# Moving five waits of a two-block transformer kernel: block order, step counts, the residual's transfers and the last banks

**Profiler page.** The page is one execution under the profiler, slowest core; times in us unless marked ns, Lnnn a source line. Parts: engine busy times, 40 slices in busy tenths (PEclk is TensorE's granted clock), DMA queues, the critical chain, the costliest instruction groups (busy, mean ns, idle before and its releaser), DMA issues.

```text
span 3083.0 us, 44081 instructions
## 1 busy us (share of the span) xinstructions
PE 3031.4 (98%) x17646; PEld 2698.7 (88%) x17646; DVE 2312.4 (75%) x3466; ACT 1672.0 (54%) x2470; POOL 476.5 (15%) x316
## 2 busy tenths in 40 slices
PE   8999999999999999999999999999999999999999
PEld 7999878888888888889898789999999988888887
DVE  4477667777776454557666589989988898999987
ACT  5454555444444344554454545599965555555544
POOL 1000000000000000000000000123323333765651
PEclk9999999999999999999999999999999999999999
DMA  6543445555555655555344657778889999999996
GB/s 209 189 158 126 128 156 177 186 185 187 187 185 188 198 188 189 189 172 179 124 139 136 205 170 227 255 268 296 294 312 355 356 361 351 402 390 386 388 388 252
DMA packets 199211, 726.79 MB, mean 236 GB/s; under 512 B 22240, under 2 KB 22368, under 8 KB 198496
## 3 DMA queue, kind: packets, MB, share of 16 engines
q1 hardware_dynamic: 161280, 585.44, 55.8%
q0 software_dynamic: 37360, 136.79, 12.1%
q10 hardware_dynamic: 368, 1.75, 0.2%
HBM read 719.24 MB, written 4.19 MB: 235 GB/s over the span
## 4 chain that ended last, share of the span: by engine, by line
PE 92%; DVE 3%; DMA 2%; ACT 2%; issue 0%; SPq 0%; ACTq 0%; DVEq 0%
PE b L2068 91%; DMA raw<-in_dn 1%; DVE wlo L1233 1%; DVE ar L1222 1%; PE b L2076 1%; ACT whi L623 0%; DMA raw<-in_up 0%; ACT ar L619 0%; ACT oh L619 0%; DMA raw<-in_w1v 0%; DVE ar L1230 0%; DVE aa L1230 0%; DMA raw<-in_plp 0%; DVE hsb L1222 0%; DMA raw<-in_wq 0%
## 5 line engine op out<-in xcount | busy, mean ns | idle before, releaser
L1233 DVE TENSOR_TENSOR wlo<-raw,whi 128x1024 fp32r<-128x1024 f32 x1030 | 1250.7, 1221 | 507.4 <-ACT whi L623 504.5
L2068 PE MATMUL b<-aa,whi 128*128 128x256 f32 (+2 forms) x6080 | 1612.3, 342 | 0.2 <-DVE wlo L1233 0.2
L623 ACT ACTIVATE whi<-raw 128x1024 fp32r<-128x1024 f32 x1030 | 1077.0, 1055 | 692.0 <-DMA raw<-in_up 190.7
L2068 PE MATMUL b<-aa,wlo 128*128 128x256 f32 (+1 forms) x4896 | 1280.3, 269 | 0.0
L2068 PEld LDWEIGHTS b<-aa,whi 128*128 128x128 f32 x6080 | 1055.0, 190 | 80.7 <-issue 12.6
L2068 PEld LDWEIGHTS b<-aa,wlo 128*128 128x128 f32 x4896 | 929.8, 190 | 10.2
L2068 PE MATMUL b<-whi,asb 128*128 128x512 f32 x1092 | 366.1, 389 | 1.7 <-DVE ex L1222 0.9
L2068 PE MATMUL b<-whi,aa 128*128 128x512 f32 x1088 | 349.6, 398 | 13.9 <-DVE aa L1233 6.8
L609 POOL DMA_INDIRECT aaf<-in_up,ex x128 | 267.6, 2091 | 165.8 <-DVE aaf L1230 162.4
L2068 PE MATMUL b<-wlo,asb 128*128 128x512 f32 x728 | 283.2, 389 | 0.0
L598 POOL DMA_INDIRECT hsb<-in_dnr,ex x128 | 188.8, 1475 | 461.6 <-DVE small L1977 452.8
(11 more groups left out here) (177 smaller groups left out, 2658.0 us busy)
## 6 DMA issues: line engine op xcount, KB each, us to landing
raw<-in_dn SPq DMA_DIRECT2D x256, 512.0 KB, 5.5
raw<-in_up SPq DMA_DIRECT2D x182, 512.0 KB, 7.1
raw<-in_wgu SPq DMA_DIRECT2D x176, 512.0 KB, 3.8
raw<-in_wdn SPq DMA_DIRECT2D x88, 512.0 KB, 4.4
raw<-in_w1fm SPq DMA_DIRECT2D x74, 512.0 KB, 3.8
raw<-in_w2fm SPq DMA_DIRECT2D x74, 512.0 KB, 3.8
raw<-in_wo SPq DMA_DIRECT2D x64, 512.0 KB, 3.8
hsb<-in_up SPq DMA_DIRECT2D x44, 512.0 KB, 7.2
```

The lines of the kernel that those rows point to most:

```text
L623: return e.activation(o, i, ACT.Copy)
L1233: return e.tensor_tensor(o, a, high.bitcast(F32), ALU.subtract)
L2068: return e.matmul(o, l, r, start=start, stop=stop)
```

**Timings so far.**

- median of 3 runs: 3086.87 us (3086.16 to 3090.74)
- the profiled execution: 3084.95 us, span 3083.0 us
- TensorE (PE) busy: 3031.4 us, 98%
- VectorE (DVE) busy: 2312.4 us, 75%
- ScalarE (ACT) busy: 1672.0 us, 54%
- GpSimd (POOL) busy: 476.5 us, 15%
- chain that ended last: PE 92%, DVE 3%, DMA 2%, ACT 2%
- granted TensorE clock, share of full speed: 0.994

**Computes.**

```python
# block 1
a = rmsnorm(h, attn_norm);  proj = a @ w_in
oa, ob, oc = hgrn2(4 heads), forgetting attention(6 heads), moba attention(6 heads)
h = h + concatenate([oa, ob, oc]) @ w_out              # the stage WO1 of the kernel
h = h + conv_ffn(rmsnorm(h))                           # GU, WDN
h = h + sigmoid(rmsnorm(h) @ w_ple_gate) * (p @ w_ple_proj)
# block 2
h = h + hybrid_mixer(rmsnorm(h))                       # V2 ... WO2
hn = rmsnorm(h)
q = hn @ w_query                                       # WQ, then scores against the sub keys
# top 16 of each half, top 16 of their 256 sums, softmax: 128 experts of 16384 for each token
u = expert_down[idx];  act = gelu(u . hn)              # D
out = h + sum(gate * act * expert_up[idx])             # UP
```

**Change tried.**

- WO1 multiplies blocks 4 to 11, then 0 to 3, as one group of twelve, then 12 to 15 as a group of four (before: 0 to 7 and 8 to 15). The stream of weights follows. The first four splits go to a new buffer FS over an area that hgrn2 no longer needs, and the first three are made while the projection is still running (after tile 21 of 24). The transposes of the next normalisation stand after units 2 and 3 of the last group (before: 4 and 6).
- The gates' loop starts two steps later on TensorE, ScalarE and VectorE.
- The scores of a head, with the steps that follow them, come one step later on all three.
- The second half of the residual x is sent behind the first two units of weights. ScalarE loads a function table at its start.
- In the last unit the two banks of the last tokens are multiplied ahead of the other two, with a semaphore of their own, and VectorE makes the four adds of the first kind before the four of the other.

```diff
+            sb("below_fs", 6144, FR, ph)
+            fs = sb("fs", 2048, FR, ph)
+            FS = [[fs[:, i * 512 + j * 256:i * 512 + j * 256 + 256] for j in range(2)] for i in range(4)]
...
-        order1, order2 = list(range(16)), list(range(8, 16)) + list(range(8))
+        order1, order2 = list(range(4, 12)) + list(range(4)) + list(range(12, 16)), list(range(8, 16)) + list(range(8))
...
+            residual(0)
             for n in range(NU):
+                if n == 2:
+                    residual(1)
...
             e.dma_start(cols[:, 0:NCOL], colsd).then_inc(s_c, 16)
+            expln()
...
             def mix1(q, n):                                   # ScalarE
                 if n == 1:
-                    e.wait_ge(s_u, U["WO1"])
+                    e.wait_ge(h_v, 60)
+                if n == 5:
+                    e.wait_ge(s_u, U["WO1"])
                 e.wait_ge(*out1_done(q))
-                cp(AH[:, q, :], OUT1[q]).then_inc(s_mxh, 1)
+                cp(FS[n - 1][0] if n < 5 else AH[:, q, :], OUT1[q]).then_inc(s_mxh, 1)
...
             def sink_heads(i, u):
                 projected[0] += i % 2
+                if i == 21:
+                    assert order1[0] in have1
+                    need1(order1[0])
...
-            rows(U["WO1"], order1[0:8], 2, tasks, need1, unit, nothing)
-            rows(U["WO1"] + 16, order1[8:16], 2, tasks, need1, unit,
+            rows(U["WO1"], order1[0:12], 2, tasks, need1, unit, nothing)
+            rows(U["WO1"] + 24, order1[12:16], 2, tasks, need1, unit,
...
             def query(hd):                                    # TensorE; one more yield on ScalarE and VectorE too
                 yield
+                yield
                 e.wait_ge(s_sk, 32)
                 e.wait_ge(s_sum, S["WQ"] + hd + 1)
...
             def gates():                                      # TensorE; on the others behind onehots(0)
                 yield
+                yield
+                yield
                 for q in range(48):
...
             def up_unit(u, i, c):
+                if i == 127:
+                    for x in range(2):
+                        rest(x).then_inc(s_rest, 1)
+                    dense(0)
+                    dense(1).then_inc(s_u, 1)
+                    return
...
             for x in range(4):                                # ScalarE, at the end
-                e.wait_ge(s_u, NU - 1 + x // 2)
+                e.wait_ge(s_rest, x + 1)
                 cp(OT[x], B[[6, 7, 2, 3][x]]).then_inc(s_ot, 1)
...
                     tt(H5[0][:, r], H5[0][:, r], B[4 - 4 * c + x], ALU.add).then_inc(s_fin, 1)
+            for c in range(2):
                 for x in range(2):
```

More of the change, by code:

```diff
@@ L312, in build @@
         with ExitStack() as ph:
+            sb("below_fs", 6144, FR, ph)
+            fs = sb("fs", 2048, FR, ph)
+            FS = [[fs[:, i * 512 + j * 256:i * 512 + j * 256 + 256] for j in range(2)] for i in range(4)]
+        with ExitStack() as ph:
             ar2 = sb("ar2", 3136, at=ph)
@@ L445, in build, with by_cols @@
         s_dot, s_act, s_gel, s_acc, s_sel = [sem(f"s_{k}") for k in ("dot", "act", "gel", "acc", "sel")]
-        s_h5, s_ot, s_f0, s_fin = [sem(f"s_{k}") for k in ("h5", "ot", "f0", "fin")]
-        order1, order2 = list(range(16)), list(range(8, 16)) + list(range(8))
+        s_h5, s_rest, s_ot, s_f0, s_fin = [sem(f"s_{k}") for k in ("h5", "rest", "ot", "f0", "fin")]
+        order1, order2 = list(range(4, 12)) + list(range(4)) + list(range(12, 16)), list(range(8, 16)) + list(range(8))
         def two(src, n0, n1):
             return [src[i, :, j * 1024:(j + 1) * 1024] for i in range(n0, n1) for j in range(2)]
[L454 to L458, removed]
+        def by_cols(src, ks):
+            return [src[k, :, c * 1024:(c + 1) * 1024] for c in range(2) for k in ks]
+        seq = (by_cols(w1v, range(16)) + two(w1fm, 0, 37) + by_cols(wo1, order1[0:12]) + by_cols(wo1, order1[12:16]) + two(wgu, 0, 88)
+               + by_cols(wdn, range(44)) + by_cols(plp, range(2)) + by_cols(plg, range(16))
                + [w2v[k, :, :] for k in range(16)] + two(w2fm, 0, 37)
-               + by_cols(wo2, 8, 12) + [wo2[q, :, c * 1024:(c + 1) * 1024] for c in range(2) for q in order2[4:16]] + two(wq, 0, 16)
+               + by_cols(wo2, order2[0:4]) + by_cols(wo2, order2[4:16]) + two(wq, 0, 16)
                + two(dn, 0, 128) + two(up, 0, 128))
@@ L488, in _, with residual @@
         def _(e):
-            for b in range(2):
+            def residual(b):
                 for t in range(2):
@@ L521, in _ @@
             for j in range(8):
-                c, b, r = j // 4, j // 2 % 2, hcol(2 * (j // 4) + j % 2)
+                b, c, r = j // 4, j // 2 % 2, hcol(j % 4)
                 e.wait_ge(s_fin, j + 1)
@@ L844, in sink_f, with mix1 @@
                 tasks.add(fgate())
+            def mix1(q, n):
+                if n == 1:
+                    e.wait_ge(h_v, 60)
+                if n == 5:
+                    e.wait_ge(s_u, U["WO1"])
+                e.wait_ge(*out1_done(q))
+                cp(FS[n - 1][0] if n < 5 else AH[:, q, :], OUT1[q]).then_inc(s_mxh, 1)
+            need1 = mixed(tasks, have1, order1, [], mix1)
             def sink_heads(i, u):
                 projected[0] += i % 2
+                if i == 21:
+                    assert order1[0] in have1
+                    need1(order1[0])
             tasks.add(hgrn())
@@ L852, in _ @@
             fm_tiles(U["QK1"], 24, tasks, unit, sink_heads)
-            def mix1(q, n):
-                if n == 1:
-                    e.wait_ge(s_u, U["WO1"])
-                e.wait_ge(*out1_done(q))
-                cp(AH[:, q, :], OUT1[q]).then_inc(s_mxh, 1)
-            need1 = mixed(tasks, have1, order1, [], mix1)
-            rows(U["WO1"], order1[0:8], 2, tasks, need1, unit, nothing)
-            rows(U["WO1"] + 16, order1[8:16], 2, tasks, need1, unit,
+            rows(U["WO1"], order1[0:12], 2, tasks, need1, unit, nothing)
+            rows(U["WO1"] + 24, order1[12:16], 2, tasks, need1, unit,
                  lambda ch, t, c, u: None if ch + c == 2 else add_h(9 + 4 * ch + 2 * c + t, t, 2 * ch + c, M[:, 0:512]))
@@ L1494, in sink_f, with mix1 @@
                 tasks.add(fgate())
+            def mix1(q, n):
+                e.wait_ge(s_mxh, n)
+                h1, l1 = FS[n - 1] if n < 5 else (AH[:, q, :], AL[:, q, :])
+                low(l1, OUT1[q], h1).then_inc(s_mxl, 1)
+            need1 = mixed(tasks, have1, order1, [], mix1)
             def sink_heads(i, u):
@@ L1503, in _ @@
             fm_tiles(U["QK1"], 24, tasks, unit, sink_heads)
[L1505 to L1511, removed]
+            rows(U["WO1"], order1[0:12], 2, tasks, need1, unit, lambda ch, t, c, u: add(2 + ch, t, 2 * ch + c, u))
+            rows(U["WO1"] + 24, order1[12:16], 2, tasks, need1, unit, lambda ch, t, c, u: add(4 + ch, t, 2 * ch + c, u))
             tasks.drain()
@@ L1835, in first_heads @@
             def first_heads():
-                for _ in range(7):
+                for _ in range(8):
                     yield
@@ L2332, in wo1_free, with early, out1_lhs @@
                 return s_add, x - 4
[L2334 to L2341, removed]
+            def early(m, at, step=2):
+                return lambda ch, n: [flip(m, 2 * ((n - at) // step) + i) for i in range(2)] if ch == 1 and n in (
+                    at, at + step) else None
+            def out1_lhs(k, t):
+                n, r = made1.index(k), slice(t * 128, (t + 1) * 128)
+                return (FS[n][0][:, r], FS[n][1][:, r]) if n < 4 else act_lhs(k, t)
+            for n, ks in enumerate((order1[0:12], order1[12:16])):
+                rows(U["WO1"] + 24 * n, ks, 2, tasks, need1,
+                     row_unit(2 + 2 * n, len(ks), out1_lhs, lambda ch, k: ch or e.wait_ge(s_mxl, made1.index(k) + 1),
+                              lambda ch, j, n=n: wo1_free(8 * n + 4 * ch + j)), nothing, early(1, 2, 1) if n else None)
             tasks.drain()
@@ L2612, in up_unit, with dense @@
                 h0, both, l0 = a[:, 0:128], a[:, 128:256], a[:, 256:384]
-                for x in range(2):
+                def dense(x):
                     hi, lo = [q[:, hcol(x)] for q in w]
@@ L2616, in up_unit, with rest @@
                     mm(B[b + x], h0, lo, False, False)
-                    mm(B[b + x], l0, hi, False, i == 127)
+                    return mm(B[b + x], l0, hi, False, i == 127)
+                def rest(x):
+                    hi, lo = [q[:, hcol(x)] for q in w]
+                    mm(B[b + 2 + x], both, hi, i == 0, False)
+                    return mm(B[b + 2 + x], both, lo, False, i == 127)
+                if i == 127:
[4 more added lines that the diff above has]
+                    return
+                for x in range(2):
+                    dense(x)
                 if u == U["UP"] + 1:
                     e.wait_ge(s_sum, S["D"] + 64)
[L2620 to L2624, removed]
+                rest(0)
```

(1 more changed line is left out.)

**Estimate beforehand.** The prediction took TensorE, busy for 3031.4 of 3083.0 us, to bound the kernel, with gains only from its waits. Its terms 2 + 5.5 + 2 + 5 + 1 = 15.5 us gave 3071.5 us, range 3065 to 3080.

**Effect.** New time over old: 0.9949, so faster.

The changed kernel takes 3070.75 us (median of 5 runs, 3069.84 to 3074.52) against 3086.82 us before (median of 5, 3086.16 to 3090.74). The ratio is 0.9949, with a 95% interval from 0.9938 to 0.9959: faster by 16.1 us. The profiled execution is one of the two longer ones, 3074.27 us with a span of 3071.2 us, and TensorE is busy for 3027.9 us of it.

What follows compares the result with a forecast made beforehand.

Steps and rivals of the forecast that it cites:

- the end: Last unit: five adds finish 1.7 us behind the last products; with other tokens' adds done first, 1 us gained.
- the gates: Gates' one-hot blocks: 6.5 us of waits, 5.3 us in one piece; two more units cover that piece, 5 us gained.
- the start: Kernel start: 7.7 us wait for x, both halves queued ahead of the first weights; sending the second later gains 2 us.
- WO1: WO1: 6.8 us of waits for split output blocks, 4.3 us in one piece; earlier first splits into own buffer gain 5.5 us.
- the scores: Before the query projection's end: 2.17 us wait for a score product that came too early; one step covers it, 2 us.
- the forecast's own rival: Ahead of the gates: VectorE is the true limit, waits only move, about 3083 us; chance of within 0.2% 0.10.

**Why the prediction was right, and where its terms were wrong.**

**The whole.** The forecast was 3071.5 us and faster; measured were 3070.75 us against 3086.82 before. The sum of 15.5 us came close to 16.1, but of its five terms only the end's held in size and reason, and the gates' in size; the start and WO1, counted as 7.5 us together, gave 13.7 in the traces, and the scores and gates, counted as 7, gave nothing there together. That the sum came so close is in good part luck: terms that were too small and terms that were too large made up for each other.

**The main cause** of the gain is the first split of WO1, which TensorE no longer waits for; by the traces it gives some 7 of the 16.1 us. The kernel before waited 4.34 us there and then ran for 6 us at a granted clock of 0.50. With these splits held back again and all else as changed, the kernel took 3079.15 us, 8.4 us more, with a wait of 4.3 us and 6 us at 0.50 behind it as before; the trace puts 4.3 us on the wait and 2.78 us on the clock.

**WO1 counted as 5.5 us: too small.** The forecast listed 6.8 us of waits for split blocks, 4.3 of them in one piece, and counted 5.5 of the 6.8 as gained. The step that failed is to take the length of a wait for its price: the half clock behind it stood at nothing. By the traces GU's first product came 13.70 us earlier, 3.57 of them from the start, so 10.1 us from WO1's part: 4.3 for the wait, some 2.8 for the clock behind it, 1.4 for the waits of the last heads; the other 1.6 us were not traced to a cause. With WO1 put back as before GU started 8.8 us later and the kernel took 3083.75 us. The rest of the term was right: the late heads' two waits (1.05 and 1.38 us) went, and one of 1.05 us came for a head that was now wanted earlier, which had been expected. No half clock followed those short waits, 1.00 stood in the windows around them.

**The start counted as 2 us: the right place, the wrong mechanism, too small.** The forecast put the wait of 7.7 us for x down to both halves of x standing ahead of the first weights, and took 2 us off. But x came only 0.2 us earlier (7.45 for 7.67 us). What moved was the first weights and the table of ScalarE, which had been loaded from 8.84 to 10.12 us, when the first transposes were there, and is now loaded at 1.27. The forecast did not see the table load at all, though the change held it. With the early load taken out the first weight product stood at 13.22 us, with the residual first again at 13.86, and with both changes at 11.83. The stage won 3.57 us: 2.02 for that, and 1.55 because the first unit of weights took 3.02 us and not 4.57. That second part is the clock again, as these windows of the first unit show, of the kernel before and of the one after (mean granted clock 0.63 and 1.00):

```profile
13.85:18.42 4.57, 4.57 (x14) 3.57 (x15) 4.57 (x9) 3.62 (x7) 0.25 (x2) 0.63 0.65 259
```

```profile
11.83:14.85 3.02, 3.02 (x14) 2.45 (x15) 2.56 (x5) 2.04 (x5) 2.73 (x8) 1.00 1.04 422
```

Of five executions with the same start the unit took 3.0 us in four and 5.00 us in one, so this part is not sure from run to run.

On the table the Trainium skill, "ScalarE: Activation LUTs", section "What ACT_TABLE_LOAD costs", gives about 1283 ns for the load. The trace agrees: 1.28 us, and the next activation follows it within 0.01 us.

**The scores counted as 2 us: wrong.** The forecast took a wait of 2.17 us for a score product that came too early, and let one step cover it. The wait shrank from 2.2 to 0.7 us as argued, but 3.5 us of waits for the low parts of weights took its place, in all six traces with the later step and in neither of the two without. VectorE, busy for 39.86 us of 40 there, does the selection and the splits in one order; that the later step puts the one in the way of the other is argued, not shown. With the scores one step earlier again the kernel took 3070.11 us, no slower.

**The gates counted as 5 us: right in size, but most of it was spent on repairing the scores.** The forecast let two steps cover a wait of 5.3 us for one-hot blocks. With the two steps taken back the kernel took 3076.51 us, 5.8 us more, with a wait of 5.53 us and then 4.5 us at a clock of 0.58. Yet from the query projection to UP the kernel before needed 735.53 us with neither step, and the changed one 736.91 with both: the scores' step makes the gate blocks come some 4.2 us later after D's start (157.06 us against 152.86), and the gates' steps pay for that. By these traces the gates' steps alone shorten the stretch by 3.5 us (732.07 with the scores' step taken back), and the scores' step takes that away again; so the losses of single parts do not add up to the gain. This is the forecast's own rival, that VectorE is the limit ahead of the gates, in part. That both parts together win about nothing rests on single executions, which differ by up to 3 us among themselves; that taking back the scores' step costs nothing and taking back the gates' much rests on medians.

**The end counted as 1 us: right.** Five adds ended 1.7 us behind the last products, and the forecast was that with the last tokens' banks done first only the last add follows its product. From the first of the last eight products (with the selection matrix SEL) to the end it was 8.06 us and is 7.07, and about as much, 7.0, in six more traces with this part. The last add now ends 0.7 us behind the last product and not 1.7, as forecast.

**What to carry to other kernels.**

A wait of TensorE of some 4 us, and now and then a shorter one, is dearer than it looks in the list of waits: read the granted clock of the microseconds behind it, and count matmuls in the window, not busy time, since a slow TensorE is busy too. Before moving a step later to cover a wait, look which engine makes what it waits for: if that engine is busy all the time there, as VectorE was, the delay moves its work onto something else that is wanted. And where several things stand ahead of a first product, as here the transfer and the table, undo them one by one: each alone may give little.

**What the runs showed of the hardware.**

The granted clock fell to half, 0.50 (1.2 GHz where 1.00 is 2.4), at an idle stretch of 4.3 us in three kernels (the one before, the one with the first splits held back, and the one with WO1 as before) and at one of 5.3 us in the kernel before. Behind it, it stayed there for 6, 6, about 3 and 3.5 us: the same wait has no fixed price. After waits of 1.05 and 1.38 us it stayed at 1.00, as this window around both shows:

```profile
447.00:455.00 8.00, 5.56 (x28) 4.39 (x27) 2.67 (x4) 3.87 (x7) 0.00 (x0) 1.00 0.42 137
```

The length of a wait alone does not tell: with WO1 as before, one of 1.94 us in UP had 3.4 us at 0.50 behind it, while the wait of 2.17 us for the score product in the kernel before and one of 2.18 us at the start of UP in the kernel after had 1.00. The Trainium skill, "TensorE: Matmul & The Clock Gate", Part 1, says that the clock is set by how busy the array has been lately and that its cost varies from run to run; the traces agree on both.

At the start the column of the clock is not to be relied on: the trace's first record of the clock can come late, at 19.0 us in the run without the early table load, and ahead of it the column shows 1.00. There, behind a wait of 2.07 us, a matmul with a low part took 0.63 us, as those at 0.50 did, and not 0.39. The durations are the surer sign.

How the price varies is seen where no part of the change acts. At the first unit of V2 the changed kernel and the one with the scores undone run the same instructions; these are windows of the first, then of the second:

```profile
1313.00:1319.00 6.00, 5.54 (x14) 4.31 (x15) 5.97 (x12) 2.26 (x3) 0.00 (x0) 0.50 0.00 0
```

```profile
1313.00:1319.00 6.00, 5.47 (x21) 4.28 (x22) 5.96 (x12) 2.66 (x4) 0.00 (x0) 0.72 0.03 5
```

So, as an estimate from these clocks, one execution lost 1.3 us there that the other did not (6 us times 0.50 less 6 us times 0.28). From GU's first product to that of the query projection all eight traces lie between 1273.2 and 1276.4 us, though their code is the same there. A difference of 2 or 3 us between single executions of this kernel is therefore no evidence.
